# Differential attention: the value units placed behind all query and key units, and the attention steps between the units reordered

### What is the reference?

```python
q, k, v, u = jnp.split(h @ ab_w_in, ...)         # T = 256 tokens, 512 columns each
s1 = einsum(q1, k1) * scale;  s2 = einsum(q2, k2) * scale
p = softmax(mask(s1)) - lam * softmax(mask(s2))
a_out = rmsnorm(p @ v, subln) * (1 - lam_init)
b_out = pool_mixer(u)
x = x + concat([a_out, b_out]) @ ab_w_out
```

### What does the change do?

The two units of values move from the third and fourth place to the fifth and sixth; the steps between the halves are listed anew. No operation is added, removed or resized.

```diff
     ab_qk(0)
     ab_qk(2)
-    ab_v()
     ab_qk(1)
     ab_qk(3)
+    ab_v()
     pool_u(1)
     pool_u(0)
     steps_at = {
         4: [("att_scores", 1, 0), ("att_scores", 1, 1), ("lam",)],
         5: [("att_norm", 1, 0)],
-        8: [("att_turn", 1, 0)],
-        10: [("att_norm", 1, 1), ("att_values", 1, 0), ("att_scores", 1, 2), ("att_turn", 1, 1)],
-        12: [("att_norm", 1, 2), ("att_scores", 1, 3), ("att_turn", 1, 2)],
-        13: [("att_norm", 1, 3), ("att_values", 1, 1), ("att_scores", 1, 4), ("att_values", 1, 2), ("att_turn", 1, 3)],
-        14: [("att_norm", 1, 4), ("att_scores", 1, 5), ("att_turn", 1, 4), ("att_values", 1, 3)],
-        15: [("att_norm", 1, 5), ("ab_sum", 0), ("att_turn", 1, 5), ("ab_turn", 0), ("att_values", 1, 4)],
-        16: [("att_values", 1, 5), ("ab_sum", 1)],
+        6: [("att_turn", 1, 0)],
+        7: [("att_norm", 1, 1)],
+        8: [("att_turn", 1, 1), ("att_scores", 1, 2)],
+        9: [("att_norm", 1, 2)],
+        10: [("att_scores", 1, 3)],
+        11: [("att_norm", 1, 3)],
+        12: [("att_values", 1, 0), ("att_values", 1, 1), ("att_turn", 1, 2), ("att_turn", 1, 3)],
+        13: [("att_scores", 1, 4), ("att_scores", 1, 5), ("att_values", 1, 2), ("att_values", 1, 3)],
+        14: [("att_norm", 1, 4), ("att_norm", 1, 5), ("ab_sum", 0)],
+        15: [("att_turn", 1, 4), ("att_turn", 1, 5), ("att_values", 1, 4)],
+        16: [("att_values", 1, 5), ("ab_turn", 0), ("ab_sum", 1)],
     }
```

### What does the profiler show before the change?

How to read it: one execution, slowest core, us unless ns; L and a number is a source line. 1 busy time by engine, 2 the same in 40 slices (tenths; PEclk the granted TensorE clock), 3 DMA queues, 4 the chain that set the end, 5 groups by cost and what they waited for, 6 DMA issues and landing times.

```text
span 1117.7 us, 17392 instructions
## 1 busy us (share of the span) xinstructions
PE 1090.0 (98%) x7390; PEld 971.7 (87%) x7390; DVE 766.1 (69%) x929; ACT 556.4 (50%) x664; POOL 36.9 (3%) x93
## 2 busy tenths in 40 slices
PE   9989999999999999999998999999999999999997
PEld 7888999999889999997787888888888888888886
DVE  5485787565658998887677665655668866655655
ACT  6467464334654444345655444444455675444443
POOL 6000000000000000000004100000000000000000
PEclk9998999999999999999999999999999999999999
DMA  8442433333445555554453455555544434555551
GB/s 309 173 167 76 151 121 145 114 114 118 170 168 197 189 189 188 189 189 154 166 184 114 151 189 188 188 189 190 190 147 151 152 120 181 189 188 189 189 188 56
DMA packets 27454, 185.05 MB, mean 166 GB/s; under 512 B 3169, under 2 KB 3681, under 8 KB 5618
## 3 DMA queue, kind: packets, MB, share of 16 engines
q1 hardware_dynamic: 26208, 182.46, 46.2%
q10 hardware_dynamic: 1170, 1.49, 0.4%
HBM read 182.89 MB, written 1.05 MB: 165 GB/s over the span
## 4 chain that ended last, share of the span: by engine, by line
PE 89%; DVE 7%; ACT 2%; issue 2%; DMA 0%; DVEq 0%; ACTq 0%
PE ps L2053 12%; PE ps L2068 12%; PE ps L2055 12%; PE ps L1983 11%; PE ps L2021 9%; PE ps L2027 9%; PE ps L2022 9%; PE ps L1989 5%; DVE low L1304 2%; PE ps L2085 1%; PE ps L2003 1%; PE ps L2403 1%; PE ps L2255 1%; PE ps L2155 0%; PE ps L2266 0%
## 5 line engine op out<-in xcount | busy, mean ns | idle before, releaser
L891 ACT ACTIVATE whi<-raw 128x2048 fp32r<-128x2048 f32 x170 | 324.1, 1912 | 330.8 <-PE ps L2068 165.8
L1304 DVE TENSOR_TENSOR low<-raw,whi 128x2048 fp32r<-128x2048 f32 x170 | 390.1, 2298 | 46.1 <-ACT whi L891 43.3
L2021 PE MATMUL ps<-hboth,whi 128*128 128x256 f32 x880 | 221.3, 289 | 5.4 <-ACT conv L980 3.3
L2022 PE MATMUL ps<-hboth,whi 128*128 128x256 f32 x880 | 217.4, 284 | 0.0
L2021 PEld LDWEIGHTS ps<-hboth,whi 128*128 128x128 f32 x880 | 169.6, 193 | 9.9 <-issue 5.0
L2022 PEld LDWEIGHTS ps<-hboth,whi 128*128 128x128 f32 x880 | 169.9, 193 | 0.7 <-issue 0.2
L2053 PE MATMUL ps<-whi,ahi 128*128 128x512 f32 x416 | 163.5, 393 | 3.5 <-issue 2.6
L2055 PE MATMUL ps<-whi,alo 128*128 128x512 f32 x416 | 162.5, 391 | 0.0
L1983 PE MATMUL ps<-hboth,whi 128*128 128x512 f32 x512 | 128.1, 392 | 0.0
L2027 PE MATMUL ps<-hboth,low 128*128 128x256 f32 x880 | 124.5, 284 | 0.0
L2068 PE MATMUL ps<-low,ahi 128*128 128x512 f32 x416 | 119.7, 389 | 0.0
(11 more groups left out here) (379 smaller groups left out, 1206.0 us busy)
## 6 DMA issues: line engine op xcount, KB each, us to landing
raw<-in_ffn_up SPq DMA_DIRECT2D x32, 1024.0 KB, 4.9
raw<-in_ffn_down SPq DMA_DIRECT2D x32, 1024.0 KB, 4.9
raw<-in_w_up SPq DMA_DIRECT2D x22, 1024.0 KB, 4.9
raw<-in_w_gate SPq DMA_DIRECT2D x12, 1024.0 KB, 4.9
raw<-in_w_down SPq DMA_DIRECT2D x11, 1024.0 KB, 4.9
raw<-in_w_dn SPq DMA_DIRECT2D x6, 1024.0 KB, 4.9
raw<-in_w_sc SPq DMA_DIRECT2D x6, 1024.0 KB, 4.9
raw<-in_w_branch SPq DMA_DIRECT2D x6, 1024.0 KB, 4.9
```

What stands on the lines that cost most here:

```text
L891: act.activation(whi[:, u % SPLIT, :], raw[:, u % RAW, :], ACT.Copy).then_inc(sem("hi_done"), 1)
L1304: dve.tensor_tensor(wlo[:, u % RAW, :], raw[:, u % RAW, :], whi[:, u % SPLIT, :].bitcast(F32), ALU.subtract).then_inc(sem("lo_done"), 1)
L2021: pe.matmul(out, wh, hi[:, k0 + k, :], start=opens and k == 0, stop=False, skip_group_check=True)
L2022: pe.matmul(out, wh, lo[:, k0 + k, :], start=False, stop=False, skip_group_check=True)
```

### How long did it take before?

| What | Value |
|---|---|
| time, median of 3 runs | 1117.92 us (1117.55 to 1119.2) |
| profiled execution: time, span | 1119.39 us, 1117.7 us |
| TensorE busy | 1090.0 us (98%) |
| VectorE busy | 766.1 us (69%) |
| ScalarE busy | 556.4 us (50%) |
| TensorE busy in 572 to 590 us, 590 to 600, 600 to 610 | 18.00, 9.53, 6.24 us |
| VectorE busy in 600 to 610 us | 7.99 us |
| first product of the output projection starts | 610.04 us |

### What was predicted before the run?

TensorE, busy 98% of the span, was taken as the bound. Old waits of about 4.3 us against new ones put the projection start, and the rest, some 2.6 us later: 1120.5 us, range 1116.8 to 1122.8.

### What happened to the run time?

The edit hardly moved the run time (+0.33%).

The changed kernel takes 1122.91 us (median of 9 runs, 1119.58 to 1126.75); the kernel before, in 9 runs on the same chips, 1119.3 us (1117.55 to 1121.8). The ratio is 1.0033, 95% interval 1.0019 to 1.0046: 3.6 us slower. The base itself stands 1.4 us above the 1117.92 us of the first three runs.

What follows compares the result with a forecast made beforehand.

Steps and rivals of the forecast that it cites:

- Direction: Whole kernel: slower by over 0.2% was given 0.49, within 0.2% 0.37, faster by over 0.2% 0.14.
- early mechanism: Second block's attention: TensorE reaches group 0's transposes near 572.1 us, VectorE's norm ends at 574.33 us; wait about 2.2 us.
- 0.5 us for the values: Second block's attention: the values come out behind a weight split on ScalarE, put at another 0.5 us.
- The waits for groups 3 and 4: Second block's attention: TensorE's waits for these map groups go, having halves of products in between; no separate size given.
- the end of the stage: Second block's attention: groups 4 and 5 together, output sum ahead of VectorE's last split (2.3 us); projection starts near 612.6 us.
- waits gone against waits new: Second block's attention: about 4.3 us of old TensorE waits against the new ones; projection start some 2.6 us later.
- The other side: Tail as fast as TensorE alone allows: 4.3 us of waits go, 2.2 come, time 1115.8 us; no separate chance given.

### Why the direction was right and the size was not

The change made the kernel 3.6 us slower (1122.91 against 1119.3 us; ratio 1.0033, interval 1.0019 to 1.0046). The main cause is that TensorE, which bounds the kernel, is asked for the transposes of map group 0 two half units after their scores, before VectorE has normalised the group: it idles 2.39 us there, and that wait is nowhere given back. Moving those transposes one half later in the changed kernel shortened the stage by 3.2 us in its traces (1.6 of them the slow half behind the wait) and the median to 1120.82 us; moving them two halves ahead in the old order alone made the kernel before 0.50% slower. The waits make 2.1 us of the 3.6; the rest goes with a lower granted clock of TensorE.

- The forecast was 1120.5 us, 2.6 us more than a base of 1117.92 us. It missed by 2.4 us: 1.4 in the base and 1.0 in the change.
- Direction and early mechanism held: a wait of 2.2 us was forecast and 2.39 us measured; 0.5 us for the values, put down without a working, and 0.49 measured. VectorE's program order (two score groups, lambda, a weight split of 2.29 us, then the norm) fixed the wait, as read. The old order had four halves between the scores and these transposes (565.98 to 577.16 us), where the forecast speaks of three; its sum does not use that count.
- The waits for groups 3 and 4 were said to go, and went. For the end of the stage the forecast's total leaves some 4.2 us of waiting (6.9 us of new waits against 4.3 old, less the two early ones), and it had 3.54 us: 0.96 before the last transposes and 2.58 before the output projection. VectorE works there without a gap from 601.39 us, and its last weight split of 2.28 us lies between the output sum and the low half, as forecast. That term was 0.7 us too large.
- The waits make 6.42 us against 4.28: 2.14 us, where 2.6 were forecast. The sum was of the right kind; that it came so near is partly luck, for the early wait was put 0.2 us too short and the end 0.7 us too long.
- The failed step is the sum "waits gone against waits new", which took a microsecond of idling to cost a microsecond and so put the loss of clock at nothing, without a reason. In the profiled execution the half unit behind the 2.39 us wait ran at a granted clock of 0.50 and took 4.44 us instead of 2.88. In that trace the waits and this half account for the whole difference of the stage (2.14 and 1.56 against 3.65 us).
- Over all runs the mean granted clock fell from 0.9947 (26 runs of the kernel before) to 0.9927. A line of time against mean clock through all 117 runs of the eight kernels with a listed clock, with an offset for each kernel, has 0.88 us per thousandth of clock, so about 1.8 us hang on it. At equal clock it puts the changed kernel 2.1 us above the kernel before (standard error 0.2), which is what the waits add up to, and 0.3 us with the transposes one half later. For the other five kernels the offset lies within about 1 us of the stage in their trace.
- That the new idle stretches bring the clock down is supported, not shown. With both waits of over 2 us filled by idle products the ratio was 1.0017 and the clock 0.9938; the old order with the early transposes went from 1.0050 and 0.9915 to 1.0029 and 0.9945 when its wait was filled. Together the mean clock was 0.9941 in the 22 runs without such a wait in the stage and 0.9926 in the 48 runs with one or two. But the filled kernels ran on another chip than most of the others (the kernel before had 0.9947 and 0.9945 on the two). With only the first of the two waits filled, or only the first removed, the clock was 0.9932 and 0.9929, which the runs do not tell apart from either side.
- The traces point the same way, but more weakly. In all eight TensorE also idles 2.22 us before 80 us and 2.14 us before 286 us, where nothing was changed. Within 1.7 us of its end, half clock followed the first in four traces and the second in two; of the seven unfilled stretches of 2.38 to 2.65 us in the stage, one. So half clock followed such a stretch in 7 of 23 cases, and by this count each new stretch adds a chance of it. It also stood between 104 and 113 us in every trace, where from 95 us on no wait is longer than 0.3 us, so long waits are not its only occasion, and a run's mean clock does not say where it fell.
- The second miss was the base: three runs gave 1117.92 us, nine gave 1119.3. Runs of the kernel before lie about 2.1 us apart as their mean clock is 0.997 or 0.994, and three runs do not average that. From the base of nine runs the forecast of 2.6 us would have stood at 1121.9.
- The other side (all 4.3 us of waits go, 2.2 come, 1115.8 us) needed an end that runs as fast as TensorE. It did not: beside the early wait, the old waits of 4.28 us came back as 4.03 us (0.49, 0.96, 2.58). Taking the scores of group 4 one half earlier did not help either (1.0036), since VectorE's weight split then fell behind them.
- One cost of the new end was not in the forecast: both of its last norms fall beside the sums that GpSimd forms for the pool (605.19 to 609.46 us). Their four operations on 128x256 maps took 3.97 us there, against 2.59 us in the kernel before, where only one of the two norms falls beside those sums. As an estimate from these rows, up to 1.4 us of the end's 3.54 us come from that; no run separates it.

What stays open: why the same wait is followed by half clock in one execution and not in another. Of the five traces with an unfilled wait of 2.38 to 2.65 us before the transposes or of 2.56 to 2.58 us before the projection, only that of the changed kernel shows the low clock in this stage.

### What carries over to other kernels?

When a step moves ahead in the program order of the bound engine, count the halves of cover between it and its producer, with the producer's own program order (here a 2.29 us split stood in it): one half of 2.9 us too few cost 2.39 us of waiting, while all the other waits of the stage shrank only from 4.28 to 4.03 us. An idle stretch of TensorE can cost more than its length: in these traces half clock followed 7 of 23 stretches of 2.14 to 2.65 us, and once it cost 1.56 us more. Take a base from enough runs to average the clock. Bunching the last groups only moved their wait to the end here, where VectorE had fixed work of its own between them and the output.

### What did the runs show of the hardware?

TensorE's clock came down behind a wait of only 2.39 us: full while it idled (573 to 575 us) and in the first 0.7 us of work, then 0.50 from 576.0 to 579.4 us, then full again. After 2.38 us and 2.65 us of idling in two other kernels it stayed at 1.00. The same shows outside the stage: one and the same idle stretch was followed by half clock in the old order with early transposes and by full clock in the kernel before (for each: the first product behind the stretch, and a window of 2 us).

```profile
285.88 0.36 PE L2021 MATMUL ps<-hboth,whi 128*128 128x256 f32 x1 [2.14 <-ACT arena L1029]
288.00:290.00 2.00, 2.00 (x11) 2.00 (x11) 0.89 (x2) 1.76 (x2) 0.00 (x0) 0.51 0.00 0
...
286.67 0.36 PE L2021 MATMUL ps<-hboth,whi 128*128 128x256 f32 x1 [2.14 <-ACT arena L1029]
288.00:290.00 2.00, 2.00 (x19) 2.00 (x19) 0.69 (x1) 2.00 (x3) 0.00 (x0) 1.00 0.06 21
```

The clock has two levels in these rows: 0.50 and 1.00, and values between, as 0.79, where the change falls inside a window. The Trainium skill ("TensorE: Matmul & The Clock Gate", Part 1: the HAM clock gate) gives the gate the same two states, 1.2 and 2.4 GHz.

At the end of the stage VectorE's operations on 128x256 maps took 1.09 and 1.26 us, then 0.72 and 0.90 us, while GpSimd formed the sums of the pool, against 0.35 and 0.48 us earlier in the same trace; the last two rows are from the kernel before:

```profile
578.51 0.35 DVE L1549 TENSOR_SCALAR arena<-arena,rsum 128x256 f32<-128x256 f32 x1
578.89 0.48 DVE L1550 SCALAR_TENSOR_TENSOR arena<-arena,rsum 128x256 f32<-128x256 f32 x1
...
605.34 1.09 DVE L1549 TENSOR_SCALAR arena<-arena,rsum 128x256 f32<-128x256 f32 x1
606.46 1.26 DVE L1550 SCALAR_TENSOR_TENSOR arena<-arena,rsum 128x256 f32<-128x256 f32 x1
...
608.08 0.72 DVE L1549 TENSOR_SCALAR arena<-arena,rsum 128x256 f32<-128x256 f32 x1
608.84 0.90 DVE L1550 SCALAR_TENSOR_TENSOR arena<-arena,rsum 128x256 f32<-128x256 f32 x1
...
599.57 0.50 DVE L1545 TENSOR_SCALAR arena<-arena,rsum 128x256 f32<-128x256 f32 x1
600.10 1.26 DVE L1546 SCALAR_TENSOR_TENSOR arena<-arena,rsum 128x256 f32<-128x256 f32 x1
```

The Trainium skill ("SBUF — State Buffer", the section on SBUF's two separate sides) says that these two engines share one pair of ports, which one holds for a whole instruction while the other waits, when VectorE's operation is in a two-port mode or has two inputs in SBUF. The rows agree in kind; no run here took GpSimd's work away. Beside GpSimd's later and smaller pool operations the other norm of the kernel before took 0.35 and 0.48 us, as elsewhere.
